# TensorE's loop over eight experts, written out as straight code

### What is the reference?

```python
def swiglu(x, w_gate, w_up, w_down):
    return (jax.nn.silu(x @ w_gate) * (x @ w_up)) @ w_down

def moe_swiglu(x, w_router, w_gate, w_up, w_down):
    logits = (x @ w_router).astype(jnp.float32)
    top_vals, top_idx = lax.top_k(logits, TOP_K)
    weights = jax.nn.softmax(top_vals, axis=-1)
    combine = jnp.sum(jax.nn.one_hot(top_idx, N_EXPERTS, dtype=jnp.float32) * weights[..., None], axis=-2).astype(x.dtype)
    out = jnp.zeros_like(x)
    for e in range(N_EXPERTS):
        out = out + combine[..., e:e + 1] * swiglu(x, w_gate[e], w_up[e], w_down[e])
    return out
```

### Which lines change?

The body of the loop becomes a function of the expert's number and of a way to turn a number into something to wait on. In the first round it is called eight times with plain numbers. The rounds in the branch keep the loop and the registers.

```diff
         def experts(r):
 
-            with pe.Fori(0, NE) as i:
-                e = i if r is None else pe.snap(r * NE + i)
-                e1 = pe.snap(e + 1)
-                lands = [pe.snap(e * (16 * CYC) + 16 * (c + 1)) for c in range(CYC)]
+            def expert(e, at):
+                e1 = at(e + 1)
+                lands = [at(e * (16 * CYC) + 16 * (c + 1)) for c in range(CYC)]
...
                 def hidden_turn(j):
-                    pe.wait_ge(e_hid, pe.snap(e * NJ + (j + 1)))
+                    pe.wait_ge(e_hid, at(e * NJ + (j + 1)))
...
                     if k == 0:
-                        pe.wait_ge(bt_ready, pe.snap(e * NJ + (j + 1)))
+                        pe.wait_ge(bt_ready, at(e * NJ + (j + 1)))
...
                         if q % 2 == 0:
-                            pe.wait_ge(y_lo, pe.snap(e * 2 + (q // 2 + 1)))
+                            pe.wait_ge(y_lo, at(e * 2 + (q // 2 + 1)))
...
+            if r is None:
+                for i in range(NE):
+                    expert(i, lambda n: n)
+            else:
+                with pe.Fori(0, NE) as i:
+                    expert(pe.snap(r * NE + i), pe.snap)
+
```

### What does the profiler show before the change?

One profiled execution on the slowest core, in us unless ns is written; L12 is line 12 of the kernel. 1 busy time (PEld: TensorE's weight loads), 2 busy tenths in 40 slices (PEclk: granted clock), 3 DMA queues, 4 the chain that ended last, 5 costly groups with the idle time before them and its releaser, 6 DMA issues.

```text
span 1655.4 us, 34464 instructions
## 1 busy us (share of the span) xinstructions
PE 1557.2 (94%) x15287; PEld 1104.8 (67%) x15287; DVE 487.5 (29%) x732; ACT 387.5 (23%) x573; POOL 40.9 (2%) x46
## 2 busy tenths in 40 slices
PE   8999999999899979989989989989989989989997
PEld 6887788887688866656656656656656655655655
DVE  5776555557745571001001001001001001001017
ACT  4433533443445431010010010010010010010022
POOL 2011000000000010000000000000000000000020
PEclk9999999999999989999999999989999999999998
DMA  9774555463453149998998998998998997997940
GB/s 377 268 266 146 184 180 199 154 220 134 159 202 105 58 173 366 395 359 326 389 355 330 389 351 330 386 354 318 394 358 301 386 381 280 381 398 271 393 166 26
DMA packets 193927, 463.86 MB, mean 280 GB/s; under 512 B 7425, under 2 KB 7441, under 8 KB 193265
## 3 DMA queue, kind: packets, MB, share of 16 engines
q1 hardware_dynamic: 191392, 450.92, 73.3%
q0 software_dynamic: 2384, 10.60, 1.7%
HBM read 460.44 MB, written 1.05 MB: 279 GB/s over the span
## 4 chain that ended last, share of the span: by engine, by line
PE 91%; DVE 4%; issue 3%; ACT 1%; POOL 0%; POOLq 0%; DVEq 0%; ACTq 0%
PE ps L1401 87%; PE ps L1845 2%; PE ps L1418 1%; DVE acc L924 1%; DVE htl L896 1%; DVE stats L933 0%; PE ps L1729 0%; PE ps L1750 0%; PE ps L1621 0%; DVE h L929 0%; DVE split L881 0%; ACT hth L598 0%; ACT split L583 0%; DVE acc L1339 0%; DVE eqk L1279 0%
## 5 line engine op out<-in xcount | busy, mean ns | idle before, releaser
L1401 PE MATMUL ps<-ring,xe 128*32 128x256 f32 (+1 forms) x8064 | 611.8, 460 | 46.5 <-issue 46.5
L1401 PEld LDWEIGHTS ps<-ring,xe 128*32 128x32 f32 x8064 | 380.3, 112 | 267.5 <-issue 72.5
L1401 PE MATMUL ps<-split,hth 128*128 128x512 f32 x1216 | 385.7, 399 | 8.7 <-DVE htl L896 4.5
L1401 PE MATMUL ps<-ring,m_bt 128*32 128x256 f32 (+1 forms) x4032 | 311.1, 451 | 0.0
L1401 PEld LDWEIGHTS ps<-split,hth 128*128 128x128 f32 x1216 | 231.7, 192 | 57.8 <-DVE htl L896 7.8
L1353 DVE TENSOR_TENSOR m_hb<-ps,m_sg 128x256 f32<-128x256 f32 x56 | 23.8, 425 | 822.6 <-ACT m_sg L832 822.6
L1401 PEld LDWEIGHTS ps<-ring,m_bt 128*32 128x32 f32 x4032 | 185.2, 110 | 99.8 <-issue 8.2
L1401 PE MATMUL ps<-split,htl 128*128 128x512 f32 x608 | 240.2, 395 | 0.0
L832 ACT ACTIVATE m_sg<-ps 128x256 f32<-128x256 f32 x56 | 21.5, 384 | 704.6 <-PE ps L1401 704.6
L881 DVE TENSOR_TENSOR split<-raw,split 128x2048 fp32r<-128x2048 f32 x50 | 114.1, 2291 | 82.9 <-ACT split L583 82.8
L1401 PEld LDWEIGHTS ps<-split,htl 128*128 128x128 f32 x608 | 116.8, 192 | 25.1
(11 more groups left out here) (222 smaller groups left out, 817.2 us busy)
## 6 DMA issues: line engine op xcount, KB each, us to landing
ring<-in_moe_w_gate_dram SPq DMA_DIRECT2D x112, 1024.0 KB, 6.7
ring<-in_moe_w_up_dram SPq DMA_DIRECT2D x112, 1024.0 KB, 8.3
ring<-in_moe_w_down_dram SPq DMA_DIRECT2D x112, 1024.0 KB, 7.7
raw<-in_gm_w_in_dram SPq DMA_DIRECT2D x14, 1024.0 KB, 12.2
raw<-in_ffn_w_gate_dram SPq DMA_DIRECT2D x14, 1024.0 KB, 5.0
raw<-in_ffn_w_up_dram SPq DMA_DIRECT2D x14, 1024.0 KB, 6.1
raw<-in_ffn_w_down_dram SPq DMA_DIRECT2D x14, 1024.0 KB, 4.9
raw<-in_fox_w_in_dram SPq DMA_DIRECT2D x12, 1024.0 KB, 5.2
```

The source lines that it names most:

```text
L1401: return nc.tensor.matmul(o, a, b, start=start, stop=stop)
```

### How fast was the old version?

| quantity | value |
|---|---|
| time, median of 3 runs | 1654.6 us (1653.86 to 1657.77) |
| the profiled execution: its own time / span | 1657.42 us / 1655.4 us |
| TensorE matmul busy (PE) | 1557.2 us, 94% of the span |
| TensorE weight load busy (PEld) | 1104.8 us, 67% |
| VectorE / ScalarE busy | 487.5 us / 387.5 us |
| bytes moved by DMA | 463.86 MB, mean 280 GB/s |
| share of PE in the chain that ended last | 91% |
| DMA of instructions (q8) | 137 packets, 2.24 MB |

### What was expected?

The prediction took TensorE to bound the expert stage: 46.5 us of idle time at the passages plus some 20 us of lost clock make 66.5 us gained, giving 1588 us, with a range of 1580 to 1606 us.

### Faster or slower?

Faster: a run takes 4.0% less time than it did.

The kernel takes 1588.0 us (median of 4 runs, 1587.85 to 1589.78) against 1654.2 us before (now the median of 4 runs too): the ratio is 0.9598, with a 95% interval from 0.9581 to 0.9614. That is 66 us less.

What follows compares the result with a forecast made beforehand.

Steps and rivals of the forecast that it cites:

- the forecast gain of 66.5 us: Expert stage: 46.5 us of TensorE idle time plus some 20 us of lost clock, all on the path that sets the end.
- 46.5 us of idle time at the passages goes: Expert stage: TensorE's 14 idle stretches, two at each of seven passages between experts, 46.5 us together, go with straight code.
- The two stops of a passage are the jump and the fetch of its first code: Passage between experts: 5.23 us and 1.54 us idle, read as the loop's jump back and first code fetch, absent from straight code.
- Idle time also costs clock, some 20 us in all: First products and scatter after each passage: between 1.7 and 3.9 us more matmul time, some 20 us for seven.
- the 16.48 us of matmul time for the eighth expert's first products and scatter: Eighth expert: about 2.78 + 13.70 us at clock 0.85, against the first expert's 12.60 us at 1.00.
- The transfers follow: Expert stage: transfers must keep up with faster TensorE, as they do mid-expert at 390 GB/s; otherwise near 1655 us.
- the straight passages would ask for less: Passages in straight code: last down and first gate and up products use six transfer slots in about 20 us.
- The other engines' loops stay hidden: Other engines' loops turn during TensorE's 10 us of gate and up products and were expected to stay hidden.
- The way to a slower kernel: Straight code stopping 1.54 us at each of 56 blocks, 86 us in all, ending at 1674 us; chance of slower 0.02.

### Why was the prediction right?

The time forecast was 1588 us, and 1588.0 us was measured. That close a hit is partly luck: the forecast gain of 66.5 us was read from one profiled execution of the kernel before, whose expert stage is in truth 68.4 us longer than with straight code, and that execution, at 1657.42 us, was 3 us slower than the median of 1654.2 us. The main cause: at each of seven passages from one expert to the next, TensorE waited for the code at the head of its loop, which had to be brought in again after the jump back. The jump took 6.4 us at the median. With a second, shorter stop behind it, TensorE was idle for 46.5 us in all, and the idle time lowered its clock, which cost another 22.0 us. With the loop, its registers and its jump kept, and only a prefetch hint for the jump and another place of the loop's head in the code (slot 96 in place of where it lay), the kernel took 1589.5 us: nearly all of the gain is the waiting for code and what it did to the clock. The packets of code on the DMA's instruction queue show the wait itself: in the kernel before, the jump's record ended 1.4 to 1.5 us after the last packet had landed, at all seven passages, and in the run of 1589.5 us the last packet landed 0.2 to 1.7 us before the jump began. That the body's code isn't kept from pass to pass is seen in the same queue: 15 or 16 packets of 16,384 bytes in each pass from the second on, against none in passes two to six of the dense layer's loop, which has a tenth of the matmuls and whose jump takes 0.2 us.

- **"46.5 us of idle time at the passages goes."** Right. The stage was idle for 46.5 us (1003.5 us less 956.9 us of matmuls, to rounding) and is idle for under 0.1 us with straight code. The prediction didn't part the fetch from the jump or the registers; the register work shows 41 and 32 ns, and a jump back on TensorE in the dense layer's shorter loop 0.2 us.
- **"The two stops of a passage are the jump and the fetch of its first code."** Right in that straight code has neither, but both are waits for code: the jump with its code there in time left TensorE idle for 0.01 us or less. The two can be parted. With the loop kept and only its head put at the start of a block of code, the second stop is gone at all seven passages and the kernel takes 1640.9 us. With the loop where it lay and only a prefetch hint for the jump, the first stop shrinks from 5.1 to 5.6 us to 3.4 to 4.0 us, the second grows from 0.7 to 2.5 us to 2.4 to 3.5 us, and the kernel takes 1655.7 us.
- **"Idle time also costs clock, some 20 us in all."** Right, a little small: the matmuls of the stage took 956.9 us and take 935.0 us, 22.0 us less. One reading behind the 20 us was off: the 16.48 us of matmul time for the eighth expert's first products and scatter included a turn of the hidden block, and are 16.23 us without it. That idle time does this without any jump was shown in straight code: with TensorE made to wait 5.62 us at each passage, the products behind the wait took 14.01 to 14.45 us instead of the 12.4 us without the wait, at a granted clock of 0.84 for the first 8.8 us at the first passage.
- **"The transfers follow."** Right. They carried 390 GB/s inside an expert before, the stage now asks for 370 GB/s on average, and TensorE waits for none of them. That the straight passages would ask for less doesn't show: the transfers ran at 387 GB/s from 725 to 747 us. Part of the room was in the passages themselves: before, in the 11.5 to 13.7 us behind the second stop, the transfers stood at 164 to 192 GB/s, as SyncE issues one only when TensorE has used a slot.
- **"The other engines' loops stay hidden."** Right: their jumps record 45 to 56 ns, and the gate and up products now show 0.0 us of idle time.
- **The way to a slower kernel**, straight code that is fetched worse than the loop's body, didn't come about: no stop is seen inside an expert or between two of them. The DMA queue for instructions even moves less, 116 packets and 1.90 MB against 137 and 2.24 MB, three packets fewer for each passage.

### What carries over to other kernels?

Look at the records of the jumps themselves: the loop's compare-and-branch of 6.4 us, beside 45 to 208 ns for others, was a wait for code here, and it came again at each pass. The packets on the DMA's instruction queue confirm it, by whether they land before the jump or after it. Where the engine bounds the time, write the loop out, or keep it and give it a prefetch hint and a place from which the hint works; the hint alone gained nothing here, since the next piece of code came late instead. Count with an idle TensorE for more than the idle time: here 46.5 us of it cost 68 us of the stage.

### What did the runs show of the hardware that was not expected?

- A prefetch hint for the jump back is worth as much as the place of the code lets it be: with the hint, the jump took 4.8 us where the loop lay, 3.3 us with the head at the start of a block, and 0.7 us with the head 96 instructions further on. The last packet of code landed 3.2 to 3.7 us after the jump began, 1.7 to 2.3 us after it, and 0.2 to 1.7 us before it. The times were 1655.7, 1613.0 and 1589.5 us.
- Idle stretches of nearly the same length don't cost the same clock. With the hint and the loop's head at the start of a block (1613.0 us), the first two passages, idle for 2.06 and 2.04 us, had their products done in 12.62 us, and the five later ones, idle for 2.10 to 2.64 us, in 14.2 to 14.3 us. What decides it stays open.
- Nor do the passages of the kernel before agree among themselves: behind the second stop the third expert's products ran at 1.00 throughout, the eighth's at a mean of 0.85, though both have two stops of like length (5.23 and 1.54 us, 5.07 and 2.15 us). What decides this stays open too.
